# Neumann doubling of an RWKV-7 chunk solver: one matmul over [N^T | S], with the sum taken on VectorE

## The chip, the cores and the metric

One Trainium2 chip, all 8 cores, with the same program on each. A core takes one prompt of 2048 tokens and 16 sample sequences of 8 tokens (128 more tokens), and no core waits for another. The metric is the device time of the slowest core in microseconds (us). A difference of about 2% is what a measurement of this kernel can tell from no change.

## What is computed

A decoder trunk of 4 layers with width 1024. Layers 0 and 2 are "even": a gated short convolution (mixer A) beside RWKV-7 time mixing (mixer B). Layers 1 and 3 are "odd": causal pooling and a spatial-gating MLP. Each layer has one input projection and one output projection. The change lies in mixer B, whose core in the reference is a scan over the tokens, for 8 heads of size 64:

```python
def step(S, inp):
    r_t, w_t, k_t, v_t, kk_t, a_t = inp
    sa = jnp.einsum('bhij,bhj->bhi', S, -kk_t)
    S = (S * w_t[:, :, None, :] + sa[..., None] * (kk_t * a_t)[:, :, None, :]
         + v_t[..., None] * k_t[:, :, None, :])
    return S, jnp.einsum('bhij,bhj->bhi', S, r_t)
```

The kernel replaces the scan by chunks of 128 tokens. Within a chunk the dependence of each token on the earlier ones is a strictly lower triangular 128x128 matrix N, and (I - N)^-1 is needed. Since N^128 = 0, it is the finite product (I + N)(I + N^2)(I + N^4)...(I + N^64), which is built by squaring N and multiplying the running product S.

## The kernel before

Tokens are stored as columns, channels as partitions. A layer works through two token groups: tg0 with two blocks of 512 prompt tokens, and tg1 with two more of them and a block with the 128 sample tokens. In each group an even layer runs norm, the low-rank projection, mixer B, mixer A and the output projection. Mixer B is a list of items: 4 pairs of heads (`pb`) times the blocks of the group. An item of a prompt block has 4 chunks, one of the sample block 1. That makes 17 x 4 chunks in each even layer, 136 in all.

The program is recorded as a list of operations. Each engine gets its own in the order in which they were recorded, and waits on semaphores that `finalize` derives from buffer names: a read waits for the last writer of that name, a write for its last writer and all readers. A name is a whole buffer, so two operations on different parts of one buffer wait for each other. TensorE does not wait for itself.

Python generators set the order. A turn of `run_streams` takes one step of `mixB_chunks` for the current item, and then one step of `mixB_prep` for the next item (projections, exponentials, products: 13 steps). A step of `mixB_chunks` takes one step of `wkv_p2` of the current chunk (4 steps: state in, solve, output, state out) and one step each of up to two `wkv_p1` (11 steps) of this and the following chunks. Three sets of buffers (`st`) rotate among the chunks.

`wkv_p1` transposes the chunk's operands, makes four products masked into `AM` (two `tt` on VectorE), transposes N into `Nping`, lets GpSimd write S = I + N^T, and then runs seven rounds `r` of the series, one in each step, for two heads `hh`. A round of before (L890 to L911) has these parts, each matmul with 128 columns:

- `psa` left half, rounds 1 to 5: `Np` times `NTp`, the next power transposed (2 matmuls).
- `psa` right half, rounds 2 to 7: identity times `Sp`, then `Np` times `Sp` added onto it in PSUM (4 matmuls).
- `psb`, rounds 1 to 6: `NTp` times `Np`, the next power (2 matmuls).
- One ScalarE copy of `psa` into the other of two `NSs` buffers (512 columns in rounds 2 to 5, 256 in the others), and one VectorE copy of `psb` into the other `Nping` (256 columns, rounds 1 to 6).

`wkv_p2` reads the result as `S7`. The trace drops the numbers in names: `NS` is any `NSs` buffer, `Nping` any of those, and `pw` one of four PSUM banks.

Of the kernel before, what the change touches and what calls it, by code (L numbers as in the profile page):

```python
# [6 lines left out]
BF16 = mybir.dt.bfloat16  # L7
AF = mybir.ActivationFunctionType
ALU = mybir.AluOpType
# [5 lines left out]
NS = 16  # L15
# [183 lines left out]
class K:  # L199
# [109 lines left out]
    def build(self):  # L309
        nc = self.nc  # L310
        d = {}
# [69 lines left out]
        self.small = self.sb("small", [128, 64])  # L381
        self.tok3s = [self.sb("tok3_%d" % i, [128, 3, 128], BF16) for i in range(3)]
        self.AMs = [self.sb("AM_%d" % i, [128, 2, 4, 128], BF16) for i in range(3)]
        self.NSs = [[self.sb("NS%d_%d" % (st, i), [128, 2, 2, 128], BF16) for i in range(2)] for st in range(3)]
        self.Npings = [[self.sb("Nping%d_%d" % (st, i), [128, 2, 128], BF16) for i in range(2)] for st in range(3)]
        self.ZT = self.sb("ZT", [64, 2, 2, 128], BF16)
        self.X = [self.sb("X%d" % i, [128, 128], BF16) for i in range(2)]
# [30 lines left out]
        self.segm = cb[:, C_SEGM:C_SEGM + NS]  # L418
        self.rep8 = c[0:8, FO + C_REP8:FO + C_REP8 + 128]

        st0 = B(fbig[:, 0:1024], ("f0", "f1"))
        st1 = B(fbig[:, 2 * FW:2 * FW + 1024], ("f2", "f3"))
        stages = [st0, st1]
        for j in range(17):
            st = stages[j % 2]
# [20 lines left out]
        for tg in TGS:  # L446
            for tbi in tg:
                g0, n, nseg, sl = TBS[tbi]
                rstd = self.norm_rstd(g0, n)
                for c0 in range(0, n, 128):  # L450
# [5 lines left out]
                    st = stages[j % 2]  # L456
# [407 lines left out]
    def wkv_p1(self, st, c, var, PF, KF, PhF, KhF, VF, QRF):  # L864
        cs = slice(c * 128, (c + 1) * 128)
        tok3, AM = self.tok3s[st], self.AMs[st]
        psT = self.pw().bitcast(BF16)
        self.tr(psT[:, 0:128], VF[:, cs], self.identb)
        self.tr(psT[:, 128:256], PhF[:, cs], self.identb)
        self.tr(psT[:, 256:384], KhF[:, cs], self.identb)  # L870
        self.copy("act", tok3.re("p a t -> p (a t)"), psT[:, 0:384])
        yield
        for hh in range(2):
            hp = slice(64 * hh, 64 * hh + 64)
            bank = self.pw()
            self.mm(bank[:, 0:256].re("p (a t) -> p a t", a=2), PF[hp, cs], QRF[hp, :, cs])
            self.mm(bank[:, 256:512].re("p (a t) -> p a t", a=2), KF[hp, cs], QRF[hp, :, cs])
            self.tt("dve", AM[:, hh, :, :].re("p a t -> p (a t)"), bank, self.maskA[var], ALU.mult)
        yield
        psTn = self.pw().bitcast(BF16)  # L880
        for hh in range(2):
            self.tr(psTn[:, hh * 128:(hh + 1) * 128], AM[:, hh, 0, :], self.identb)
        Nping = self.Npings[st]
        Ncur = Nping[0]
        self.copy("act", Ncur.re("p h t -> p (h t)"), psTn[:, 0:256])
        yield
        NSb = self.NSs[st]
        self.tt("pool", NSb[1][:, 1, :, :], AM[:, :, 0, :], self.identb.un(1).bc([128, 2, 128]), ALU.add)
        yield
        for r in range(1, 8):  # L890
            NTp = AM[:, :, 0, :] if r == 1 else NSb[(r - 1) % 2][:, 0, :, :]
            Sp = NSb[(r - 1) % 2][:, 1, :, :]
            Np = Nping[(r - 1) % 2]
            psa = self.pw()
            if r <= 5:
                for hh in range(2):
                    self.mm(psa[:, hh * 128:(hh + 1) * 128], Np[:, hh, :], NTp[:, hh, :])
            if r >= 2:
                for hh in range(2):
                    sx = psa[:, 256 + hh * 128:256 + (hh + 1) * 128]  # L900
                    self.mm(sx, self.identb, Sp[:, hh, :], start=True, stop=False)
                    self.mm(sx, Np[:, hh, :], Sp[:, hh, :], start=False, stop=True)
            if r <= 6:
                psb = self.pw()
                for hh in range(2):
                    self.mm(psb[:, hh * 128:(hh + 1) * 128], NTp[:, hh, :], Np[:, hh, :])
            lo = 0 if r <= 5 else 256
            hi = 512 if r >= 2 else 256
            self.copy("act", NSb[r % 2].re("p a h t -> p (a h t)")[:, lo:hi], psa[:, lo:hi])
            if r <= 6:  # L910
                self.copy("dve", Nping[r % 2].re("p h t -> p (h t)"), psb[:, 0:256])  # L911
            yield

    def wkv_p2(self, st, pb, c, sample, QRF, eL):
        nsg = NS if sample else 1
        wsl = 128 // nsg
        tok3, AM = self.tok3s[st], self.AMs[st]
        S7 = self.NSs[st][1][:, 1, :, :]
        i64 = self.identb[0:64, 0:64]
        for hh in range(2):  # L920
            hp = slice(64 * hh, 64 * hh + 64)
# [20 lines left out]
        for hh in range(2):  # L942
            self.mm(ps[:, hh * 64:(hh + 1) * 64], S7[:, hh, :], Xc[:, hh * 64:(hh + 1) * 64])
        Xn = self.X[1]
# [321 lines left out]
```

How the kernel before makes its waits and increments, by code:

```python
    def finalize(self):  # L58
# [63 lines left out]
            eng = self.eng_obj[o.eng]  # L122
            wd = waited[o.eng]
            req = {}
            for d in o.deps:
                key = id(d.sem)
                if key not in req or req[key][1] < d.semval:
                    req[key] = (d.sem, d.semval)
            for key, (sem, val) in req.items():
                if wd.get(key, 0) >= val:
                    continue
                eng.wait_ge(sem, val)
                wd[key] = val
                n_wait += 1
            ins = o.fn(eng)
            if o.signaled:
                ins.then_inc(o.sem, 16 if o.is_dma else 1)
        for q, h in dma_hist.items():
            eng = self.eng_obj[q]
            last = {}
            for o in h:
                last[id(o.sem)] = o
            for o in last.values():
                eng.wait_ge(o.sem, o.semval)
        return len(ops), n_wait, max(cnt.values())
```

## Time and profile before

| | before |
|---|---|
| two runs, us | 4811.39 and 4847.4, median 4829.4 |
| profiled execution, us | 4812.0 (span of its slowest core 4811.0) |
| spans of the 8 cores | 4764.7 to 4811.0 |
| PE (TensorE matmul) busy | 2787.4 us, 58% |
| DVE (VectorE) busy | 2121.6 us, 44% |
| ACT (ScalarE) busy | 1632.0 us, 34% |
| POOL (GpSimd) busy | 516.6 us, 11% |

A row of the trace names the source line (often that of a helper: L275 is `mm`, L252 the ScalarE `copy`, L254 the VectorE `copy`, L224 `tt`), the engine, the operation, output and inputs. PE busy counts overlapping matmuls of a pipeline at their full length, so it says less than the distance between two starts. "PEclk" and "granted clock" give TensorE's clock as a share of 2.4 GHz; it has two levels, 1.0 (2.4 GHz) and 0.5 (1.2 GHz). The chain of waits follows the work that ended last backwards, from each instruction to what released it.

### The profile page before, as it was taken

To read this page: it belongs to the slowest core of one execution; us is meant where nothing else is said; L and a number is where in the kernel's file an instruction comes from. 1 tells how busy PE (TensorE), PEld (TensorE's weight loads), DVE (VectorE), ACT (ScalarE), POOL (GpSimd) and SP (SyncE) were. 2 spreads that over 40 slices of the span, in tenths; PEclk is the share of its full clock that TensorE was granted. 3 is DMA by queue.
4 is the path that set the end of the run, shared out by engine and by line. 5 is a ranking of instruction groups with operands and counts; after the bars stand their busy time and mean duration, and the time that the engine had idled before them with its cause. 6 is when DMAs were issued, how large, how long until landed. Compare 5 with 4: busy or idle time off the path is not lost.

```text
span 4811.0 us, 57588 instructions; the slowest of 8 cores (4764.7 to 4811.0 us)
## 1 busy us (share of the span) xinstructions
PE 2787.4 (58%) x16905; PEld 1561.2 (32%) x17084; DVE 2121.6 (44%) x4090; ACT 1632.0 (34%) x3853; POOL 516.6 (11%) x569
## 2 busy tenths in 40 slices
PE   5466568465565675644556666746556566564454
PEld 3333333243343432212233333223334343221133
DVE  2455543445545543332345554445554554233233
ACT  2454441344444322121145444244444432212111
POOL 0111111101111110100011111110111111010000
PEclk8566567566556687767756656855555568786776
DMA  4000014010100242314300001401010024231521
GB/s 101 7 3 10 10 18 44 3 10 10 19 10 10 29 55 22 40 15 28 35 7 3 10 10 18 46 1 14 5 18 10 9 30 53 22 40 14 29 34 57
DMA packets 305775, 109.47 MB, mean 23 GB/s; under 512 B 291264, under 2 KB 298048, under 8 KB 305472
## 3 DMA queue, kind: packets, MB, share of 16 engines
q0 software_dynamic: 275280, 73.39, 16.3%
q1 hardware_dynamic: 30192, 32.39, 3.0%
q8 instruction: 148, 2.42, 0.2%
q14 instruction: 155, 1.27, 0.1%
HBM read 163.82 MB, written 15.30 MB: 37 GB/s over the span
## 4 chain that ended last, share of the span: by engine, by line
PE 40%; DVE 22%; ACT 12%; DMA 12%; issue 11%; POOL 1%; DVEq 1%; ACTq 0%; another core or an unknown queue 0%; POOLq 0%; SPq 0%
PE px L275 16%; PE pj L275 11%; PE pw L275 9%; DMA ws<-w_in_even 6%; DVE fbig L224 5%; DVE AM L224 4%; ACT fbig L243 3%; DVE hT L237 2%; DVE fbig L237 2%; ACT NS L252 2%; DMA opool<-fbig 2%; DMA ws<-w_out_odd 2%; ACT L243 2%; DVE Nping L254 1%; PE pw L279 1%
## 5 line engine op out<-in xcount | busy, mean ns | idle before, releaser
L275 PE MATMUL pw<-NS,Nping 128*128 128x128 bf16 x2720 | 537.8, 289 | 230.4 <-ACT NS L252 98.4
L254 DVE CAST Nping<-pw 128x256 bf16<-128x256 f32 x816 | 336.6, 421 | 588.0 <-PE pw L275 344.0
L275 PE MATMUL pj<-hT,ws 128*128 128x512 bf16 (+1 forms) x2008 | 507.1, 403 | 106.8 <-DMA ws<-w_in_even 60.2
L252 ACT CAST NS<-pw 128x512 bf16<-128x512 f32 (+1 forms) x952 | 455.2, 492 | 287.8 <-PE pw L275 271.0
L275 PE MATMUL px<-hT,ws 128*128 128x512 bf16 (+1 forms) x1802 | 444.9, 401 | 90.5 <-DVE hT L237 35.3
L275 PE MATMUL pw<-NS,cb 128*128 128x128 bf16 x1632 | 405.9, 293 | 152.6 <-ACT NS L252 152.4
L275 PEld LDWEIGHTS pw<-NS,Nping 128*128 128x128 bf16 x2720 | 307.4, 127 | 324.5 <-issue 317.2
L224 DVE TENSOR_TENSOR fbig<-fbig 128x512 f32<-128x512 f32 (+5 forms) x504 | 338.9, 672 | 110.5 <-ACT fbig L243 59.1
L275 PEld LDWEIGHTS pj<-hT,ws 128*128 128x128 bf16 x2064 | 201.9, 110 | 346.3 <-issue 236.8
L275 PEld LDWEIGHTS px<-hT,ws 128*128 128x128 bf16 x1856 | 188.9, 109 | 322.2 <-issue 199.6
L243 ACT ACTIVATE fbig<-fbig 128x512 f32<-128x512 f32 (+1 forms) x385 | 218.0, 566 | 207.5 <-DVE fbig L270 97.3
L275 PEld LDWEIGHTS pw<-NS,cb 128*128 128x128 bf16 x1632 | 216.1, 133 | 178.9 <-issue 177.6
L275 PE MATMUL pw<-Nping,NS 128*128 128x128 bf16 x1360 | 268.7, 297 | 0.0
L224 POOL TENSOR_TENSOR NS<-AM,cb 128x256 bf16<-128x256 bf16 x136 | 99.1, 728 | 1011.6 <-DVE AM L224 525.9
L224 DVE TENSOR_TENSOR AM<-pw,cb 128x512 bf16<-128x512 f32 x272 | 186.9, 690 | 38.8 <-PE pw L275 18.0
L243 ACT ACTIVATE b<-xF 128x512 bf16<-128x512 f32 (+1 forms) x200 | 102.4, 557 | 286.7 <-DVE xF L224 208.8
L252 ACT COPY fbig<-pj 128x512 f32<-128x512 f32 (+1 forms) x143 | 72.9, 510 | 334.3 <-PE pj L275 260.3
L252 ACT COPY fbig<-px 128x512 f32<-128x512 f32 (+2 forms) x86 | 47.0, 546 | 397.1 <-PE px L275 243.0
L224 POOL TENSOR_TENSOR b<-fbig 128x512 bf16<-128x512 f32 (+1 forms) x80 | 94.0, 1176 | 801.6 <-DVE fbig L229 473.4
L287 POOL DMA_DIRECT2D ws<-w_in_even x132 | 116.4, 883 | 533.1 <-DMA ws<-w_in_even 421.6
L275 PEld LDWEIGHTS pw<-Nping,NS 128*128 128x128 bf16 x1360 | 162.6, 141 | 0.0
L237 DVE SCALAR_TENSOR_TENSOR fbig<-fbig,prm 128x512 f32<-128x512 f32 (+1 forms) x210 | 145.3, 692 | 21.9 <-DVE fbig L224 0.2
(167 smaller groups left out, 4515.8 us busy)
## 6 DMA issues: line engine op xcount, KB each, us to landing
ws<-w_in_even POOLq DMA_DIRECT2D x132, 256.0 KB, 4.5
ws<-w_in_odd POOLq DMA_DIRECT2D x64, 256.0 KB, 4.4
fbig<-xtok SPq DMA_DIRECT2D x17, 512.0 KB, 4.5
ytok<-fbig SPq DMA_DIRECT2D x17, 512.0 KB, 2.6
ws<-w_out_even POOLq DMA_DIRECT2D x32, 256.0 KB, 4.4
ws<-w_out_odd POOLq DMA_DIRECT2D x32, 256.0 KB, 4.4
Hs<-swkv SPq DMA_DIRECT2D x8, 512.0 KB, 3.3
owkv<-Hs SPq DMA_DIRECT2D x8, 512.0 KB, 2.6
```

What stands on the lines that cost most here:

```text
L224: self.P.op(eng, lambda e: e.tensor_tensor(out=out.ap, in0=a.ap, in1=b.ap, op=op), reads=_nm(a, b), writes=_nm(out))
L237: self.P.op(eng, lambda e: e.scalar_tensor_tensor(out=out.ap, in0=a.ap, scalar=_ap(s), in1=b.ap, op0=op0, op1=op1), reads=_nm(a, s, b), wr ...
L243: self.P.op("act", lambda e: e.activation(out=out.ap, in_=a.ap, func=func, bias=_ap(bias), scale=_ap(scale)), reads=_nm(a, scale, bias), w ...
L252: self.P.op("act", lambda e: e.copy(out=out.ap, in_=a.ap), reads=_nm(a), writes=_nm(out))
L254: self.P.op(eng, lambda e: e.tensor_copy(out=out.ap, in_=a.ap), reads=_nm(a), writes=_nm(out))
L275: self.P.op("pe", lambda e: e.matmul(out.ap, lhsT=lhsT.ap, rhs=rhs.ap, start=start, stop=stop), reads=_nm(lhsT, rhs), writes=_nm(out))
L279: self.P.op("pe", lambda e: e.transpose(out=out.ap, in_=a.ap, identity=ident.ap), reads=_nm(a, ident), writes=_nm(out))
L287: self.P.dma(q, lambda e: e.dma_start(out=_ap(out), in_=_ap(a)), reads=_nm(a), writes=_nm(out))
```

## The change

Each set gets one buffer `BIG` in place of two `NSs`: four blocks, N^T in block 0, zeros in block 1 (from three memsets of VectorE at the start), S in block 2, block 3 unused. From round 2 on a matmul of a head takes N^T and S together as its 256 columns, and the identity matmuls are gone. VectorE adds [0 | S] to `psa` and writes [N^T | S] back in place, 512 columns in each of the rounds 2 to 7. The copy of `psb` in rounds 2 to 6 moves from VectorE to ScalarE. Round 1 keeps its two copies. Rounds 6 and 7 now compute N^T too, which nothing uses.

```diff
-        self.NSs = [[self.sb("NS%d_%d" % (st, i), [128, 2, 2, 128], BF16) for i in range(2)] for st in range(3)]
+        self.BIGs = [self.sb("NS%d" % st, [128, 4, 2, 128], BF16) for st in range(3)]
...
+        for st_ in range(3):
+            self.memset("dve", self.BIGs[st_], 0.0)
...
-        NSb = self.NSs[st]
-        self.tt("pool", NSb[1][:, 1, :, :], AM[:, :, 0, :], self.identb.un(1).bc([128, 2, 128]), ALU.add)
-        yield
+        BIG = self.BIGs[st]
+        NT = BIG[:, 0, :, :]
+        S = BIG[:, 2, :, :]
+        self.tt("pool", S, AM[:, :, 0, :], self.identb.un(1).bc([128, 2, 128]), ALU.add)
+        yield
+        bq = BIG.re("p (q two) h t -> p q two (h t)", two=2)
         for r in range(1, 8):
-            NTp = AM[:, :, 0, :] if r == 1 else NSb[(r - 1) % 2][:, 0, :, :]
-            Sp = NSb[(r - 1) % 2][:, 1, :, :]
+            NTp = AM[:, :, 0, :] if r == 1 else NT
             Np = Nping[(r - 1) % 2]
             psa = self.pw()
-            if r <= 5:
+            if r == 1:
                 for hh in range(2):
                     self.mm(psa[:, hh * 128:(hh + 1) * 128], Np[:, hh, :], NTp[:, hh, :])
-            if r >= 2:
+            else:
+                pv = psa.re("p (a h t) -> p a h t", a=2, h=2)
+                bh = BIG.re("p (q two) h t -> p q two h t", two=2)
                 for hh in range(2):
-                    sx = psa[:, 256 + hh * 128:256 + (hh + 1) * 128]
-                    self.mm(sx, self.identb, Sp[:, hh, :], start=True, stop=False)
-                    self.mm(sx, Np[:, hh, :], Sp[:, hh, :], start=False, stop=True)
+                    self.mm(pv[:, :, hh, :], Np[:, hh, :], bh[:, :, 0, hh, :])
             if r <= 6:
                 psb = self.pw()
                 for hh in range(2):
                     self.mm(psb[:, hh * 128:(hh + 1) * 128], NTp[:, hh, :], Np[:, hh, :])
-            lo = 0 if r <= 5 else 256
-            hi = 512 if r >= 2 else 256
-            self.copy("act", NSb[r % 2].re("p a h t -> p (a h t)")[:, lo:hi], psa[:, lo:hi])
-            if r <= 6:
+            if r == 1:
+                self.copy("act", NT.re("p h t -> p (h t)"), psa[:, 0:256])
                 self.copy("dve", Nping[r % 2].re("p h t -> p (h t)"), psb[:, 0:256])
+            else:
+                self.tt("dve", bq[:, :, 0, :], psa.re("p (a x) -> p a x", a=2),
+                        BIG[:, 1:3, :, :].re("p a h t -> p a (h t)"), ALU.add)
+                if r <= 6:
+                    self.copy("act", Nping[r % 2].re("p h t -> p (h t)"), psb[:, 0:256])
             yield
...
-        S7 = self.NSs[st][1][:, 1, :, :]
+        S7 = self.BIGs[st][:, 2, :, :]
```

The order on TensorE, in the first item of layer 0, where chunk 1 enters round 2 (`NS1_1` is the second `NSs` buffer of set 1, `cb` the identity, `pw1` and `pw2` are `psa` and `psb`, and `pj0` rows belong to the preparation of the next item). Before:

```order
L275 MATMUL pj0<-lora,lora2_s 128x512
L275 MATMUL pw1<-NS1_1,Nping1_1 128x128 x2
L275 MATMUL pw1<-NS1_1,cb 128x128
L275 MATMUL pw1<-NS1_1,Nping1_1 128x128
L275 MATMUL pw1<-NS1_1,cb 128x128
L275 MATMUL pw1<-NS1_1,Nping1_1 128x128
L275 MATMUL pw2<-Nping1_1,NS1_1 128x128 x2
```

And in the changed kernel, at the same place, with round 2 of the other chunk behind it:

```order
L275 MATMUL pj0<-lora,lora2_s 128x512
L275 MATMUL pw1<-NS1,Nping1_1 128x2x128 x2
L275 MATMUL pw2<-Nping1_1,NS1 128x128 x2
L275 MATMUL pw3<-NS2,Nping2_1 128x2x128 x2
L275 MATMUL pw0<-Nping2_1,NS2 128x128 x2
```

Eight matmuls of 128 columns have become two of 256 and two of 128; the preparation's matmuls stand where they stood.

The order on VectorE at that place, from round 1 of the two chunks on (`fbig` and `b3` rows are the preparation of the next item). Before:

```order
L254 CAST Nping1_1<-pw2 128x256
L254 CAST Nping2_1<-pw0 128x256
L254 CAST Nping1_0<-pw2 128x256
L254 CAST Nping2_0<-pw0 128x256
L229 TENSOR_SCALAR fbig<-fbig,prm 128x512
L254 CAST Nping1_1<-pw2 128x256
L254 CAST Nping2_1<-pw0 128x256
L224 TENSOR_TENSOR fbig<-fbig 128x512
```

And in the changed kernel:

```order
L254 CAST Nping1_1<-pw2 128x256
L254 CAST Nping2_1<-pw0 128x256
L224 TENSOR_TENSOR NS1<-pw1,NS1 128x2x256
L224 TENSOR_TENSOR NS2<-pw3,NS2 128x2x256
L229 TENSOR_SCALAR fbig<-fbig,prm 128x512
L224 TENSOR_TENSOR NS1<-pw1,NS1 128x2x256
L224 TENSOR_TENSOR NS2<-pw3,NS2 128x2x256
L224 TENSOR_TENSOR fbig<-fbig 128x512
```

From round 2 on each cast of 256 columns is replaced, in its place, by an addition over 512 columns; round 7, which had no VectorE operation, gets one as well.

## Rows read from the trace of the kernel before

**Rows 1.** Page: the span, busy time by engine, granted clock in 40 slices
```profile
span 4811.0 us, 57588 instructions; the slowest of 8 cores (4764.7 to 4811.0 us)
PE 2787.4 (58%) x16905; PEld 1561.2 (32%) x17084; DVE 2121.6 (44%) x4090; ACT 1632.0 (34%) x3853; POOL 516.6 (11%) x569
PEclk8566567566556687767756656855555568786776
```
**Rows 2.** The four stretches of mixer B: us, busy by engine, granted clock, DMA share
```profile
157.00:697.00 540.00, 329.74 (x2461) 213.72 (x2478) 273.11 (x521) 260.77 (x613) 72.08 (x73) 0.60 0.08 8
910.00:1626.00 716.00, 405.93 (x3206) 264.23 (x3225) 370.33 (x761) 324.21 (x789) 83.86 (x97) 0.60 0.08 11
2443.00:2979.00 536.00, 330.70 (x2471) 214.36 (x2490) 275.50 (x525) 261.62 (x616) 72.61 (x74) 0.60 0.08 8
3185.00:3909.00 724.00, 416.29 (x3198) 269.75 (x3217) 369.28 (x760) 325.34 (x788) 83.78 (x97) 0.58 0.07 11
```
**Rows 3.** Chain of waits: shares by engine (page), by line in those four stretches
```profile
PE 40%; DVE 22%; ACT 12%; DMA 12%; issue 11%; POOL 1%; DVEq 1%; ACTq 0%; another core or an unknown queue 0%; POOLq 0%; SPq 0%
...
by line: PE pw L275 18.0%; issue 13.1%; DMA ws<-w_in_even 10.7%; PE pj L275 8.4%; PE px L275 5.0%; ACT fbig L243 5.0%; DVE AM L224 4.6%; DVE fbig L224 4.2%; ACT NS L252 3.7%; DVE Nping L254 3.5%; ACT L243 3.1%; PE pw L279 2.9%; PE py L275 2
by line: PE pw L275 17.1%; issue 12.1%; PE pj L275 8.5%; DVE AM L224 8.3%; DMA ws<-w_in_even 7.7%; PE px L275 6.5%; DVE fbig L224 6.0%; ACT fbig L243 3.8%; ACT NS L252 3.5%; DVE Nping L254 2.3%; ACT L243 2.1%; PE py L275 2.0%; PE pw L279 2.
by line: PE pw L275 17.4%; issue 13.3%; DMA ws<-w_in_even 10.0%; PE pj L275 8.4%; ACT fbig L243 5.1%; PE px L275 5.0%; DVE AM L224 4.8%; DVE fbig L224 4.7%; ACT NS L252 3.9%; DVE Nping L254 3.6%; ACT L243 3.1%; PE py L275 2.8%; PE pw L279 2
by line: PE pw L275 16.6%; issue 11.8%; PE pj L275 10.2%; DVE AM L224 8.1%; DMA ws<-w_in_even 7.3%; PE px L275 6.7%; DVE fbig L224 5.6%; ACT fbig L243 3.9%; ACT NS L252 3.4%; DVE Nping L254 2.4%; ACT L243 2.1%; PE py L275 2.1%; PE pw L279 2
```
**Rows 4.** Page: groups of the series, xcount | busy, mean ns | idle before
```profile
L275 PE MATMUL pw<-NS,Nping 128*128 128x128 bf16 x2720 | 537.8, 289 | 230.4 <-ACT NS L252 98.4
L254 DVE CAST Nping<-pw 128x256 bf16<-128x256 f32 x816 | 336.6, 421 | 588.0 <-PE pw L275 344.0
L275 PE MATMUL pw<-NS,cb 128*128 128x128 bf16 x1632 | 405.9, 293 | 152.6 <-ACT NS L252 152.4
L275 PE MATMUL pw<-Nping,NS 128*128 128x128 bf16 x1360 | 268.7, 297 | 0.0
L224 DVE TENSOR_TENSOR AM<-pw,cb 128x512 bf16<-128x512 f32 x272 | 186.9, 690 | 38.8 <-PE pw L275 18.0
```
**Rows 5.** Timeline, TensorE: mask matmuls of a chunk, then one round
```profile
410.63 0.61 PE L275 MATMUL pw<-yTa 64*128 64x256 bf16 x4
...
412.61 0.31 PE L275 MATMUL pw<-NS,cb 128*128 128x128 bf16 x1
412.71 0.31 PE L275 MATMUL pw<-NS,Nping 128*128 128x128 bf16 x1
412.82 0.31 PE L275 MATMUL pw<-NS,cb 128*128 128x128 bf16 x1
```
**Rows 6.** Groups by shape: the ScalarE copies of a round
```profile
L252 ACT CAST NS<-pw 128x512 bf16<-128x512 f32 x544 | 313.5, 583 | 198.8 <-PE pw L275 194.0 <-PE pw L279 2.1 <-PE py L275 1.4
L252 ACT CAST NS<-pw 128x256 bf16<-128x256 f32 x408 | 148.4, 370 | 89.0 <-PE pw L275 77.0 <-PE pw L279 8.4
```
**Rows 7.** Operations on `AM` in the first stretch: us, PE, PEld, DVE, POOL
```profile
157.00:697.00 540.00, 59.50 (x370) 30.94 (x370) 41.44 (x60) 23.76 (x30) 0.60 0.08 8
```
**Rows 8.** Timeline, VectorE: a cast and the mask behind it
```profile
432.67 0.42 DVE L254 CAST Nping<-pw 128x256 bf16<-128x256 f32 x1 [1.20 <-PE pw L275]
433.14 1.49 DVE L224 TENSOR_TENSOR AM<-pw,cb 128x512 bf16<-128x512 f32 x2
```
**Rows 9.** Instructions of L254: durations min/median/max, first and last start
```profile
L254 DVE COPY xF<-px x12: 691/692/693, 17.5 to 72.1; 128x512 f32<-128x512 f32 x12
```
**Rows 10.** Two stretches inside one item: us, busy by engine, granted clock
```profile
431.00:446.00 15.00, 11.25 (x88) 7.13 (x87) 6.34 (x14) 7.23 (x20) 1.33 (x2) 0.50 0.00 0
...
456.00:463.00 7.00, 6.86 (x52) 3.47 (x51) 4.57 (x10) 4.07 (x11) 0.00 (x0) 1.00 0.01 2
```

## The prediction

> **What bounds the kernel now.** I read the page's busy shares first [rows 1]: no engine is near its limit, TensorE 58% by a count that lets overlapping matmuls add up, VectorE 44%, ScalarE 34%. The change touches mixer B alone, so I next took the stretches in which `Nping` is worked on [rows 2]. They last 540 + 716 + 536 + 724 = 2516 us, 52% of the span. In them VectorE is busy 1288 us (51%), ScalarE 1172 us (47%). The reader is to see that three engines are loaded about alike and take turns: a round of the series goes from TensorE through a copy to TensorE again, and each engine works strictly in its order, so what stands ahead of a copy delays it. TensorE's granted clock is about 0.60 there: a mix of its levels, mostly 1.2 GHz.
>
> The third view is the chain of waits [rows 3]. For the whole kernel it gives TensorE 40%, VectorE 22% and ScalarE 12%. By line, in the four stretches in turn, with the share times the length:
>
> - matmuls into `pw` (L275): 97 + 122 + 93 + 120 = 433 us
> - ScalarE copies into `NS`: 20 + 25 + 21 + 25 = 91 us
> - VectorE casts into `Nping`: 19 + 16 + 19 + 17 = 72 us
>
> So the series sets the pace for about 600 us, and nothing else is needed to price the change: each engine's saved or added time counts only as far as it lies on this chain.
>
> **Part 1, TensorE does less.** Rounds 2 to 5 (4 x 136 = 544 of them) had 8 matmuls of 128 columns, 1024 columns, and now have 2 x 256 + 2 x 128 = 768. Round 6 had 6 x 128 = 768 and has 768; round 7 had 512 and has 512; round 1 is as it was. So only 256 columns go, in 544 rounds, though 20 of 46 matmuls of each chunk are gone. The tempting sum is 2720 matmuls by their mean of about 290 ns [rows 4], 790 us, and it is wrong, as those durations overlap: the starts stand 0.107 us apart [rows 5], which is 128 columns at 1.2 GHz. At the mean clock of 0.60 [rows 2] 256 columns take 256 / (2400 x 0.60) = 0.178 us, and 544 of that make 97 us. On the chain lies a share of it: the series occupies 136 x 46 x 128 columns = 556 us at that clock and the mask matmuls 136 x 0.61 = 83 us [rows 5], so 433 of 639 us, 68%, are on the chain. Gain: 0.68 x 97 = **66 us**. That the 256 columns come from two places in `BIG` costs nothing that I can see: the mask matmuls read their 256 columns in two pieces as well, and four take 0.61 us [rows 5].
>
> The Trainium skill (TensorE: Matmul & The Clock Gate, Back-to-back issue gap) puts the distance between starts at columns over clock, with only some 2.5 ns more for each matmul at the full clock. By it the 20 dropped instructions themselves are worth at most 136 x 20 x 2.5 ns = 7 us (an estimate from that page), so the sum would be the same by the rule and by the row.
>
> **Part 2, ScalarE does less.** In rounds 2 to 5 its copy shrinks from 583 to 370 ns [rows 6]: 544 x 0.213 = 116 us. Round 6 keeps a copy of 256 columns. Round 7 loses one: 136 x 0.370 = 50 us. Of the 455 us of these copies 91 us (20%) are on the chain. Gain: 0.20 x 166 = **33 us**.
>
> **Part 3, VectorE does more.** In rounds 2 to 6 a cast of 421 ns becomes an addition over 512 columns with one operand in PSUM. Its nearest row is the mask operation, same width, PSUM f32 and SBUF bf16 in, bf16 out: 690 ns [rows 4]. That is 680 x 0.269 = 183 us. Round 7 gets one that had none: 136 x 0.690 = 94 us. Together **277 us more**. Three memsets stand ahead of everything: each is two widths of 512, at 0.69 us [rows 9] under 1.4 us, and VectorE has nothing to do before 17.5 us [rows 9], so they cost nothing; without that cover they would cost 4 us.
>
> How much of the 277 us is on the chain is what the forecast hangs on. The low end is the share of the casts: 72 of 337 us, 21%. The high end is that of the mask operations where no sample block mixes in: 4.6% of 540 = 25 us on the chain, of 41.4 us [rows 7], 60%. VectorE as a whole is between: 22% of 4811 = 1058 of 2122 us, 50% [rows 1, 3]. Two things pull upward from the casts. The masks of one chunk stand right behind the round of the other: the cast ended at 433.09, the mask began at 433.14 [rows 8], and there is only 38.8 us of idle time before all 272 of them [rows 4]; a longer operation there moves the masks, the transposes that wait for them and GpSimd's S. And since the addition writes the buffer that `psb` reads as weights, it waits for `psb` as well: counted from the end of `psa`, a round's result was ready after 0.58 (ScalarE) or 0.21 + 0.42 = 0.63 us (VectorE), and is now ready after 0.21 + 0.69 = 0.90 us, plus semaphores. With TensorE's 0.21 us saved the loop of a lone chunk is about 0.06 us longer than before. I take 45%: 0.45 x 277 = **125 us**.
>
> **Sum.** -66 - 33 + 125 = +26 us on the profiled execution's own 4812, so 4838. The median of the two runs shown, 4829, lies 17 us above that execution, so I forecast 4855. With the ends of part 3 the sum is 0.21 x 277 - 99 = -41 us (4788 in such a median) and 0.60 x 277 - 99 = +67 us (4896).
>
> **Rival A, VectorE's work is hidden: faster.** For it: VectorE is idle for 588 us before the 816 casts, 0.72 us each, mostly for TensorE [rows 4], and is busy only half of the time. Then -99 us remain: 4730, 2.1% less. Against it: that idle time lies before the operation, and the growth comes behind it, where the next round waits.
>
> **Rival B, VectorE becomes the bound: slower.** Its load in mixer B rises from 1288 to 1565 us, 62%, with the preparation's additions queued between the rounds, while TensorE and ScalarE fall. If each round now ends on the addition, the gains of parts 1 and 2 go off the chain, and the 277 us count at 60 to 70%: +166 to +194 us, so 4995 to 5023. It passes +2% (97 us) at a share of 35% where the gains are lost, and at (97 + 99) / 277 = 71% where they stay.
>
> **Rival C, the clock falls: slower.** Inside one item the granted clock is 1.00 for 7 us, where rounds and projections stand close (6.86 us busy), and 0.50 over 15 us, where TensorE works 11.25 us with gaps [rows 10]. Fewer columns and longer waits could take the full level away. TensorE's lines make some 38% of the chain in mixer B, 950 us; a mean of 0.60 is one fifth of the time at the upper level, and all of its columns at half speed would cost up to 0.2 x 950 = 190 us. I price a third of it, 60 us, beside the forecast's 26: 4915, and twice that where it hits harder. The stretches at full clock are made by the projections, which stay, so I give it little.
>
> The rule beside it is the Trainium skill's (TensorE: Matmul & The Clock Gate, Why this matters for your kernels): a TensorE that pauses goes back to the lower clock. [rows 10] agree in direction.
>
> **How the numbers follow.** The forecast has 0.55, with a range of its own from 4788 to 4896. Rival A has 0.15, B 0.22, C 0.08. The range leaves out the outer part of A (below 4750) and the upper part of B: 4750 to 4980. Faster by over 2% (about what a measurement of this kernel can tell from no change) is nearly all of A: 0.13. Slower by over 2% is most of B and the harder half of C, with a little of the forecast: 0.25. The rest, 0.62, is within 2%.
>
> **What would show each step.** Matmul starts 0.107 us apart for 128 columns and 0.213 us for 256 at the lower clock, and 16905 PE instructions down to about 14200 (part 1). ScalarE copies into `Nping` of 0.37 us, its busy time down by 166 us (part 2). Additions into `NS` of about 0.69 us, x816, VectorE busy up by 277 us to about 2400 (part 3). The chain in mixer B should give these additions some 0.45 of their 563 us, and less to `pw` matmuls than 433 us. If their share is under a quarter, A was right; if it is above 0.6 and TensorE's idle time before the rounds is nearly all for VectorE, B; if the granted clock in the four stretches falls below 0.57, C. The forecast is wrong if the addition takes other than 0.69 us, if the mask operations stop following directly behind it, or if the stretches outside mixer B change by more than 10 us.

## The result and the profile after

| | before | changed kernel |
|---|---|---|
| median, us (runs) | 4809.4 (42) | 4828.0 (43) |
| ratio, 95% interval | | 1.0045 (1.0026 to 1.0065) |
| profiled execution, slowest core, us | 4811.0 | 4803.1 |
| four stretches of mixer B, us, median of the 8 cores | 2576 (2571 to 2580) | 2599 (2589 to 2604) |

The change makes the kernel slower by 0.45%, some 22 us. A program on all 8 cores runs in one of two states, and ratios and means over executions are taken here from the faster one, medians from all. One span can't show an effect of this size: outside mixer B the cores of the two profiled executions took 2189 to 2236 and 2187 to 2211 us, more apart than the effect is large. Mixer B alone varies by 9 us from core to core in the kernel before and by 14 us in the changed one, so it is the first ruler for what follows. Its four stretches are measured here from the first copy of transposed tokens to the last matmul into `py`, which is 2577 us on the slowest core of before, a little wider than the 2516 us of [rows 2]. The busy times of that core in those limits (columns as in [rows 2]):

```profile
144.00:704.00 560.00, 342.81 (x2527) 219.37 (x2546) 280.87 (x535) 266.48 (x629) 75.16 (x77) 0.60 0.09 9
905.00:1633.00 728.00, 415.90 (x3299) 270.14 (x3317) 374.06 (x767) 327.49 (x799) 84.74 (x98) 0.59 0.08 12
...
sum 2577.00, PE 1527.55 PEld 985.14 DVE 1309.35 ACT 1188.96 POOL 320.14; mean PE 381.89 PEld 246.28 DVE 327.34 ACT 297.24 POOL 80.04
```

The same view of the changed kernel:

```profile
146.00:712.00 566.00, 329.80 (x1906) 170.94 (x1904) 335.81 (x567) 229.46 (x597) 75.50 (x77) 0.58 0.09 9
903.00:1637.00 734.00, 409.79 (x2597) 224.11 (x2595) 436.26 (x802) 287.59 (x762) 84.60 (x98) 0.57 0.08 11
...
sum 2599.00, PE 1479.18 PEld 790.34 DVE 1543.20 ACT 1034.17 POOL 320.24; mean PE 369.80 PEld 197.58 DVE 385.80 ACT 258.54 POOL 80.06
```

ScalarE lost 155 us of busy time, VectorE gained 234, and the stretches of these two cores grew by 22. Each operation has the length that the forecast gave it: the addition took 687 ns, ScalarE's copy of `psb` 371. The page of the changed kernel, engines and the groups that answer to [rows 4]:

```profile
PE 2739.7 (57%) x14364; PEld 1367.6 (28%) x14364; DVE 2359.5 (49%) x4229; ACT 1478.4 (31%) x3717; POOL 516.6 (11%) x569
L224 DVE TENSOR_TENSOR NS<-pw,NS 128x512 bf16<-128x512 f32 x816 | 551.4, 687 | 378.8 <-PE pw L275 277.6
L275 PE MATMUL pw<-NS,Nping 128*128 128x256 bf16 x1632 | 464.9, 387 | 475.5 <-DVE NS L224 369.1
L252 ACT CAST Nping<-pw 128x256 bf16<-128x256 f32 x680 | 247.2, 371 | 378.1 <-PE pw L275 309.1
L224 DVE TENSOR_TENSOR AM<-pw,cb 128x512 bf16<-128x512 f32 x272 | 185.9, 687 | 32.2 <-PE pw L275 17.6
```

The line to look at is the second group: before a round's matmuls into `psa` TensorE now stands idle for 475 us in all, 369 of them for VectorE's addition. In the kernel before, the same matmuls waited for ScalarE's and VectorE's copies; the view of all waits gave there:

```profile
PE pw L275 <- ACT NS L252: 250.8, 195, 5.3
PE pw L275 <- DVE Nping L254: 92.5, 160, 1.8
```

and now:

```profile
PE pw L275 <- DVE NS L224: 369.1, 347, 5.3
PE pw L275 <- ACT Nping L252: 46.6, 31, 3.7
```

(in total, times, longest, in us). 343 us of waiting for the two copies became 416. The chain of waits in the first two stretches, as [rows 3]:

```profile
by line: PE pw L275 15.0%; issue 13.8%; PE pj L275 10.1%; DMA ws<-w_in_even 9.5%; DVE NS L224 7.3%; PE px L275 6.8%; DVE AM L224 5.5%; DVE fbig L224 3.9%; ACT fbig L243 3.6%; ACT L243 2.9%; PE py L275 2.9%; PE pw L279 2.7%; DVE Hp L237 2.0%
by line: PE pw L275 13.3%; issue 12.4%; PE pj L275 10.6%; DVE AM L224 7.7%; DVE NS L224 7.6%; PE px L275 7.4%; DMA ws<-w_in_even 7.3%; DVE fbig L224 5.4%; ACT fbig L243 4.0%; PE pw L279 2.0%; ACT L243 1.9%; DVE Hs L224 1.7%; PE py L275 1.7%
```

With the other two stretches `pw` matmuls have 373 us of the chain (before 435 in these limits) and the additions 193 us, 35% of their 551.

### The profile page after: what moved, and what is told of

Same layout as the page of the kernel before. It is cut to its first block, busy times and chain, and to the rows that moved or that the text cites. A ratio compares the mean times of both kernels' runs of the same rounds, so it can differ in the third digit from the quotient of the medians.

```text
span 4803.1 us, 52454 instructions; the slowest of 8 cores (4781.5 to 4803.1 us)
## 1 busy us (share of the span) xinstructions
PE 2739.7 (57%) x14364; PEld 1367.6 (28%) x14364; DVE 2359.5 (49%) x4229; ACT 1478.4 (31%) x3717; POOL 516.6 (11%) x569
## 4 chain that ended last, share of the span: by engine, by line
PE 40%; DVE 25%; DMA 12%; issue 11%; ACT 11%; POOL 1%; DVEq 1%; ACTq 0%; POOLq 0%; SPq 0%
PE px L275 17%; PE pj L275 12%; PE pw L275 8%; DMA ws<-w_in_even 5%; DVE fbig L224 5%; DVE NS L224 4%; DVE AM L224 4%; ACT fbig L243 3%; DVE hT L237 2%; DVE fbig L237 2%; DMA opool<-fbig 2%; ACT L243 2%; PE pw L279 1%; DMA ws<-w_out_odd 1%; ACT fbig L252 1%
## 5 line engine op out<-in xcount | busy, mean ns | idle before, releaser
L224 DVE TENSOR_TENSOR NS<-pw,NS 128x512 bf16<-128x512 f32 x816 | 551.4, 687 | 378.8 <-PE pw L275 277.6
L275 PE MATMUL pw<-NS,Nping 128*128 128x256 bf16 x1632 | 464.9, 387 | 475.5 <-DVE NS L224 369.1
L275 PE MATMUL pj<-hT,ws 128*128 128x512 bf16 (+1 forms) x2064 | 520.4, 406 | 88.5 <-DMA ws<-w_in_even 47.9
L252 ACT CAST Nping<-pw 128x256 bf16<-128x256 f32 x680 | 247.2, 371 | 378.1 <-PE pw L275 309.1
L275 PEld LDWEIGHTS pw<-NS,Nping 128*128 128x128 bf16 x1632 | 127.5, 112 | 623.7 <-issue 617.3
L275 PEld LDWEIGHTS pw<-Nping,NS 128*128 128x128 bf16 x1360 | 195.8, 144 | 78.0
L224 DVE TENSOR_TENSOR AM<-pw,cb 128x512 bf16<-128x512 f32 x272 | 185.9, 687 | 32.2 <-PE pw L275 17.6
L275 PE MATMUL pj<-b,cb 128*128 128x512 bf16 (+1 forms) x144 | 72.5, 523 | 153.2 <-DVE b L237 113.7
L237 DVE SCALAR_TENSOR_TENSOR hT<-xF,prm,fbig 128x512 bf16<-128x512 f32 (+1 forms) x160 | 107.4, 671 | 94.0 <-ACT fbig L243 79.1
```

What stands on the lines that cost most here:

```text
L224: self.P.op(eng, lambda e: e.tensor_tensor(out=out.ap, in0=a.ap, in1=b.ap, op=op), reads=_nm(a, b), writes=_nm(out))
L237: self.P.op(eng, lambda e: e.scalar_tensor_tensor(out=out.ap, in0=a.ap, scalar=_ap(s), in1=b.ap, op0=op0, op1=op1), reads=_nm(a, s, b), wr ...
L252: self.P.op("act", lambda e: e.copy(out=out.ap, in_=a.ap), reads=_nm(a), writes=_nm(out))
L275: self.P.op("pe", lambda e: e.matmul(out.ap, lhsT=lhsT.ap, rhs=rhs.ap, start=start, stop=stop), reads=_nm(lhsT, rhs), writes=_nm(out))
```

## The experiments

All give the ratio of the time to the kernel before, with its 95% interval, and the four stretches of mixer B as the median of 8 cores with their range. The stretches come from one profiled execution of each, and a difference of under some 10 us in them is not read. The table sets two things beside them: TensorE's granted clock in the stretches (mean of the 8 cores), and a second ruler, the mean span of the 8 cores over all executions behind the ratio, less that of the kernel before in executions taken beside them, with its standard error.

| version | mixer B, us | clock there | mean span against before, us |
|---|---|---|---|
| before | 2576 | 0.590 | |
| changed | 2599 | 0.577 | the split version stands in |
| TensorE's part alone | 2526 | 0.582 | -44 (4) |
| ScalarE's part alone, rounds 2 to 5 | 2540 | 0.600 | -24 (3) |
| VectorE's part alone, rounds 2 to 6 | 2660 | 0.585 | +91 (6) |
| changed, matmuls split | 2597 | 0.579 | +26 (4) |
| round 7 | 2578 | 0.597 | +2 (4) |
| changed, two named blocks | 2561 | 0.575 | -10 (3) |
| the same, GpSimd's wait put back | 2556 | 0.578 | -28 (3) |
| before, separate names | 2565 | 0.594 | -4 (3) |
| changed, less N^T | 2561 | 0.577 | -26 (3) |
| both edits | 2535 | 0.574 | -32 (3) |
| balanced | 2509 | 0.579 | -60 (3) |
| balanced, S first | 2555 | 0.575 | -18 (3) |

The two rulers agree within some 12 us and not better.

### TensorE's part alone

```diff
-                    self.mm(sx, self.identb, Sp[:, hh, :], start=True, stop=False)
-                    self.mm(sx, Np[:, hh, :], Sp[:, hh, :], start=False, stop=True)
+                    if r >= 6:
+                        self.mm(sx, self.identb, Sp[:, hh, :], start=True, stop=False)
+                    self.mm(sx, Np[:, hh, :], Sp[:, hh, :], start=(r < 6), stop=True)
```

> Part 1 alone, in the kernel before: the two identity matmuls of rounds 2 to 5 are left out (256 of 1024 columns), so S is not accumulated in these rounds and the solve is another one; both copies stay as they are. Theory (additive shares of the chain): 68% of 97 us, so mixer B 66 us shorter (from 2576 to about 2510 us, all cores' stretches), 1.4% of the time. Rival (the copies close the loop, TensorE's saving only turns into waiting for ScalarE and VectorE): under 20 us.

Measured: 0.990 (0.986 to 0.994), mixer B 2526 us (2520 to 2535), 50 less. The rival is out: TensorE's columns are on the critical way even though TensorE is far from full, though for 51% of their 97 us (46% by the second ruler) and not for 68%. TensorE's waits for the two copies rose from 343 to 360 us, so a part of the saving turned into waiting. The sum line of one core has the saving, with VectorE and ScalarE as in the kernel before:

```profile
sum 2524.00, PE 1434.47 PEld 884.21 DVE 1308.40 ACT 1189.21 POOL 320.41; mean PE 358.62 PEld 221.05 DVE 327.10 ACT 297.30 POOL 80.10
```

### ScalarE's part alone, rounds 2 to 5

```diff
-            lo = 0 if r <= 5 else 256
+            lo = 0 if r == 1 else 256
...
+        for st_ in range(3):
+            self.memset("dve", self.NSs[st_][0], 0.0)
```

> Part 2 alone, in the kernel before: in rounds 2 to 5 ScalarE copies only the S half of the product (256 columns for 512), so N^T stays that of an early round and the solve is another one; 116 us of ScalarE time go. Theory: 20% of it, mixer B 23 us shorter. Rival (VectorE's copy, which starts later, is always the one the next round waits for): 0 us. Other rival (ScalarE's queue closes most rounds): 60 us or more.

Measured: 0.996 (0.993 to 0.999), mixer B 2540 us (2530 to 2555), 36 less: 31% of 116 us, between the theory's 23 and the second rival's 60. The second ruler gives 24 less, 21%, which is the theory's value, and the profiled execution had a higher granted clock in the stretches (0.600) than that of the kernel before (0.590). So the first rival is out, and the chain's share of 20% is not shown to be wrong.

### VectorE's part alone, rounds 2 to 6

```diff
-                self.copy("dve", Nping[r % 2].re("p h t -> p (h t)"), psb[:, 0:256])
+                if r == 1:
+                    self.copy("dve", Nping[1].re("p h t -> p (h t)"), psb[:, 0:256])
+                else:
+                    self.copy("dve", self.Npw[st][r % 2], psb.re("p (a x) -> p a x", a=2))
```

`Npw` is the `Nping` buffer together with a spare block.

> Part 3 alone but for round 7, in the kernel before: the VectorE cast of rounds 2 to 6 takes 512 columns for 256 (the second half goes to a spare block; the result stays the same), about 0.69 for 0.42 us, 183 us more on VectorE. TensorE and ScalarE as before. Theory: 45% of it, mixer B 82 us longer (from 2576 to about 2658). Hidden: under 38 us (the casts' own 21%). VectorE the bound: 110 us (60%) up to 183.

Measured: 1.020 (1.015 to 1.025), mixer B 2660 us (2647 to 2672), 84 more; the theory said 82. The second ruler has 91 more. The widened cast is as long as assumed, and TensorE's waits for it have more than doubled, from 92.5 us, while those for ScalarE's fell from 251 to 209:

```profile
L254 DVE CAST Npb<-pw 128x512 bf16<-128x512 f32 x680 | 468.4, 689 | 471.2 <-PE pw L275 308.2 <-PE pw L279 92.7 <-ACT X L252 28.3
```

```profile
PE pw L275 <- DVE Npb L254: 205.5, 274, 1.7
```

183 us of VectorE's time cost 84, 46% (50% by the second ruler). That is the term on which the forecast hung, and for rounds 2 to 6 it stands.

### Are fewer matmuls worth something by themselves?

```diff
-                    self.mm(pv[:, :, hh, :], Np[:, hh, :], bh[:, :, 0, hh, :])
+                    for a in range(2):
+                        self.mm(pv[:, a, hh, :], Np[:, hh, :], bh[:, a, 0, hh, :])
```

> The changed kernel with each matmul of 256 columns split again into two of 128 with the same weights: same columns, 12 more matmuls and weight loads in a chunk, 1632 in all. If columns alone count, no difference to the changed kernel (mixer B 2599 us, plus or minus 8). If fewer instructions are worth something by themselves (weight loads of 0.1 us, issue), it is longer: by up to 1632 x 0.1 us = 163 us if the loads stood in the way. The Trainium skill (TensorE: Matmul & The Clock Gate, Back-to-back issue gap) would make it at most 4 us, an estimate from that page.

Measured: 1.006 (1.003 to 1.009) against the changed kernel's 1.0045, mixer B 2597 us (2591 to 2603) against 2599. No difference. TensorE's timeline of the split kernel and of the changed one, a round each; the start of the next group is 0.39 and 0.37 us behind:

```profile
414.43 0.58 PE L275 MATMUL pw<-NS,Nping 128*128 128x128 bf16 x4 [0.71 <-DVE NS L224]
414.82 0.42 PE L275 MATMUL pw<-Nping,NS 128*128 128x128 bf16 x2
```

```profile
414.54 0.59 PE L275 MATMUL pw<-NS,Nping 128*128 128x256 bf16 x2
414.91 0.42 PE L275 MATMUL pw<-Nping,NS 128*128 128x128 bf16 x2
```

Fusing into a wide matmul, by itself, gains nothing here; dropping the identity's columns does.

### Round 7

```diff
-            self.copy("act", NSb[r % 2].re("p a h t -> p (a h t)")[:, lo:hi], psa[:, lo:hi])
+            if r == 7:
+                self.copy("dve", NSb[1].re("p a h t -> p (a h t)"), psa)
+            else:
+                self.copy("act", NSb[r % 2].re("p a h t -> p (a h t)")[:, lo:hi], psa[:, lo:hi])
```

> Round 7 alone, in the kernel before: its copy moves from ScalarE (256 columns, 0.37 us) to VectorE, 512 columns wide (0.69 us; only the S half is used, the result stays the same). By the shares that the first runs gave (VectorE 46%, ScalarE 31%): +0.46 x 94 - 0.31 x 50 = +27 us, mixer B from 2576 to 2603 us, that is all of what the change costs (+23). Rival (round 7 closes no loop of the series, so it is hidden): under 8 us. Other rival (it stands straight ahead of the solve that waits for S7): 0.32 us of longer copy for each of 136 chunks and more, over 43 us.

Measured: 1.002 (0.999 to 1.006), mixer B 2578 us (2570 to 2582), 2 more. The second ruler has 2 more as well. This expectation, and with it the prediction's price for round 7, was wrong: moved to VectorE and almost doubled, the last copy of a chunk costs next to nothing. TensorE's waits for the two copies stayed at 350 us, where they were 343, which fits the rival: no further round waits for it. The ratio's interval alone reaches up to 27 us, and the clock in these stretches was 0.597 for 0.590, so a cost of some 10 us is not ruled out.

The four parts give -50 - 36 + 84 + 2 = 0 us by the stretches and -44 - 24 + 91 + 2 = +25 us, give or take 9, by the second ruler; the change costs 22 to 26. The sum alone can't tell whether a term is missing. But one difference between the two kernels is in none of the four parts, and it can be tried by itself.

### The wait that a shared name adds

In the kernel before, ScalarE's copy of `psa` could start as soon as `psa` was done. The addition writes in place, into the buffer that the `psb` matmuls read, so it waits for them. This version alternates N^T between blocks 0 and 1 of the same buffer, with zeros in block 2 and S in block 3, and gives each a name:

```diff
+        self.BIGs = [[B(b.ap[:, 0:4:3], ("NTa%d" % st, "SS%d" % st)), B(b.ap[:, 1:4:2], ("NTb%d" % st, "SS%d" % st)),
+                      B(b.ap[:, 2:4], ("SS%d" % st,)), B(b.ap, ("NTa%d" % st, "NTb%d" % st, "SS%d" % st))] for st, b in enumerate(self.BIGs)]
...
-                self.tt("dve", bq[:, :, 0, :], psa.re("p (a x) -> p a x", a=2),
-                        BIG[:, 1:3, :, :].re("p a h t -> p a (h t)"), ALU.add)
+                self.tt("dve", nxt.re("p a h t -> p a (h t)"), psa.re("p (a x) -> p a x", a=2),
+                        BIG[2].re("p a h t -> p a (h t)"), ALU.add)
```

> The changed kernel with N^T in two blocks by turns and a name for each, so that the addition no longer waits for the two psb matmuls that read N^T (0.21 us at the lower clock); order, widths and columns as they are. If that wait closes rounds (the addition is on the chain some 285 times in mixer B): up to 60 us less than the changed kernel's 2599, I expect about 20. Rival (VectorE is late for another reason, its own queue): no difference.

Measured: 0.998 (0.994 to 1.002), mixer B 2561 us (2552 to 2577), 38 less than the changed kernel, from waits alone: no operation became shorter. First the timeline of the changed kernel, then that of this version, at the same place of the program:

```profile
433.10 0.58 PE L275 MATMUL pw<-NS,Nping 128*128 128x256 bf16 x2 [1.68 <-ACT ZT L252]
433.48 0.42 PE L275 MATMUL pw<-Nping,NS 128*128 128x128 bf16 x2
434.07 0.69 DVE L224 TENSOR_TENSOR NS<-pw,NS 128x512 bf16<-128x512 f32 x1 [1.12 <-PE pw L279]
```

```profile
428.40 0.59 PE L275 MATMUL pw<-NS,Nping 128*128 128x256 bf16 x2 [1.68 <-ACT ZT L252]
428.78 0.42 PE L275 MATMUL pw<-Nping,NS 128*128 128x128 bf16 x2
429.17 0.69 DVE L224 TENSOR_TENSOR NS<-pw,NS 128x512 bf16<-128x512 f32 x1 [0.91 <-PE pw L275]
```

VectorE is idle in both. It starts 0.39 us after `psa` ended (433.68) in the first and 0.18 us after it (428.99) in the second: the difference is the two `psb` matmuls. The same holds over the whole trace. Of the 816 additions some 250 find VectorE idle for over 0.3 us; their median start is 0.389 us after `psa` in the changed kernel and 0.176 us here. TensorE's waits for the addition fell from 369.1 us in 347 to

```profile
PE pw L275 <- DVE NS L224: 324.0, 253, 5.4
```

The split of names takes a second dependence away: in round 1 ScalarE's copy of N^T no longer waits for GpSimd's S. So it was put back:

```diff
-            NT = B(nxt.ap[:, 0], nxt.names[0])
+            NT = B(nxt.ap[:, 0], nxt.names if r == 1 else nxt.names[0])
```

> The previous version with two N^T blocks (mixer B 2561 us) differs from the changed kernel in a second thing: ScalarE's copy of N^T in round 1 no longer waits for GpSimd's S, as they have different names. Here this wait is back and all else stays. If the 38 us came from the wait for psb: 2561 again. If they came from GpSimd's S: 2599. No wait of ScalarE for GpSimd's S shows among the changed kernel's waits, so I expect 2561.

Measured: 0.994 (0.991 to 0.997), mixer B 2556 us (2550 to 2565). GpSimd's S has no part in it; the 38 to 43 us are those of the wait for `psb`. By the second ruler they are 36 and 54, counted from the +26 of the split kernel, which has the columns and waits of the changed one. The clock is not behind them: it was 0.575 and 0.578 in the two versions and 0.577 in the changed kernel. Without this wait the change makes the kernel faster, by 0.6% in this version, clear of noise, and by 0.2% in the first, which is not clear of it. So the wait decides whether the change costs anything. The twin of it, the kernel before with separate names for N^T and S in its odd buffer:

> The same question in the kernel before: the two halves of the NS buffer of the odd rounds (N^T and S) get a name each, nothing else. If the name kept ScalarE or TensorE waiting for GpSimd's S there: mixer B under 2565 us. I expect 2576, no difference.

Measured: 1.000 (0.997 to 1.003), mixer B 2565 us (2559 to 2573). The time and the second ruler say no difference, the stretches say 11 us less. That shows how far one profiled execution can be off: the clock in it was 0.594 for 0.590, which would go with about half of the 11 us by the slope given under rival C below. The rest is open.

### Taking away what nobody reads

```diff
+            elif r >= 6:
+                for hh in range(2):
+                    self.mm(psa[:, 256 + hh * 128:256 + (hh + 1) * 128], Np[:, hh, :], S[:, hh, :])
...
+                if r >= 6:
+                    self.tt("dve", S.re("p h t -> p (h t)"), psa[:, 256:512], S.re("p h t -> p (h t)"), ALU.add)
+                else:
```

> The changed kernel without the N^T of rounds 6 and 7, which nothing uses: two matmuls of 128 columns for two of 256, and an addition of 256 columns (0.42 us) for 512. VectorE 73 us less (x 0.46 = 34), TensorE 272 x 0.178 = 48 us less (x 0.51 = 25): mixer B 2540 us, 59 less than the changed kernel and 36 less than before. Rival (the late rounds are hidden): 2590 or more.

Measured: 0.994 (0.991 to 0.997), mixer B 2561 us (2555 to 2571), 38 less where 59 were expected. If VectorE's part of round 7 counts for nothing, as measured above, the expectation is 25 + 17 = 42 us; if TensorE's columns of round 7 count for nothing either, it is about 30. The run doesn't tell these apart. TensorE's waits for the additions did not fall (369.4 us, where they were 369.1), so the gain is not in them. The narrow additions take 419 ns each:

```profile
L224 DVE TENSOR_TENSOR NS<-pw,NS 128x256 bf16<-128x256 f32 x272 | 112.8, 419 | 79.6 <-PE pw L275 70.5 <-PE pw L279 5.6 <-PE px L275 1.8
```

Both edits together:

> The two edits that helped the changed kernel together: N^T in two named blocks (was worth 38 us) and no N^T in rounds 6 and 7 (was worth 38 us). If they are independent: mixer B 2599 - 76 = 2523 us, 53 less than before. If both only shorten the same wait (rounds 6 and 7 without N^T no longer wait for psb either, which is 136 of the 680 waits for it, and a wait taken away twice counts once): 2530 to 2545.

Measured: 0.994 (0.992 to 0.996), mixer B 2535 us (2528 to 2545), 64 less than the changed kernel where 38 + 38 = 76 would be independent. That fits a part that both take away and that counts once. But the ratio is no better than those of the run before this one and of the one with the wait for GpSimd put back, 0.994 each, and the second ruler has this version only 4 us ahead of the latter, no more than its error. So it is not shown that the second edit adds anything to the first.

### A version that beats both

From the measured shares: keep VectorE's work narrow, share no buffer, compute nothing in vain. ScalarE copies N and N^T, VectorE adds S in a buffer of its own:

```diff
+            if r <= 6:
+                psb = self.pw()
+                for hh in range(2):
+                    self.mm(psb[:, hh * 128:(hh + 1) * 128], NTp[:, hh, :], Np[:, hh, :])
+                if r <= 5:
+                    for hh in range(2):
+                        self.mm(psb[:, 256 + hh * 128:256 + (hh + 1) * 128], Np[:, hh, :], NTp[:, hh, :])
+            if r >= 2:
+                psa = self.pw()
+                for hh in range(2):
+                    self.mm(psa[:, hh * 128:(hh + 1) * 128], Np[:, hh, :], S[:, hh, :])
+            if r <= 6:
+                hi = 512 if r <= 5 else 256
+                self.copy("act", nxt.re("p a h t -> p (a h t)")[:, 0:hi], psb[:, 0:hi])
+            if r >= 2:
+                self.tt("dve", Sf, psa[:, 0:256], Sf, ALU.add)
```

> A version meant to beat both: psb holds N and N^T together and ScalarE copies both (512 columns, 0.58 us, rounds 1 to 5; 256 in round 6), psa holds S alone and VectorE adds it in place (256 columns, about 0.42 us, rounds 2 to 7), no identity matmuls, psb first. Against before: TensorE 1536 columns less in a chunk, 145 us (x 0.51 = 74), ScalarE 22 us less (x 0.31 = 7), VectorE the same: mixer B 2495 us, about 1.7% of the time. Rival (with both copies of N on ScalarE its queue closes the rounds): over 2540 us.

Measured: 0.989 (0.985 to 0.994), mixer B 2509 us (2496 to 2514), 67 less than before where 81 were expected. The second ruler has 60 less. It is the fastest version here, 1.1% faster than before and, by the ratio of the two ratios, 1.5% faster than the changed kernel. What a round waits for now is ScalarE:

```profile
L252 ACT CAST NN<-pw 128x512 bf16<-128x512 f32 x680 | 390.0, 584 | 160.4 <-PE pw L275 155.5 <-PE pw L279 0.4 <-ACT Hb L252 0.2
L275 PE MATMUL pw<-NN 128*128 128x128 bf16 x2448 | 361.8, 293 | 316.9 <-ACT NN L252 305.4 <-DVE SS L224 7.7
L224 DVE TENSOR_TENSOR SS<-pw,SS 128x256 bf16<-128x256 f32 x816 | 335.8, 420 | 537.2 <-PE pw L275 426.2 <-PE pw L279 67.1 <-PE px L275 30.0
```

That the order within a round matters for the same reason was tried by putting the S matmuls first:

> The version with both copies of N on ScalarE and S alone on VectorE (mixer B 2509 us), but with the matmuls of S ahead of those of N and N^T in each round. The copy of N then starts 256 columns (0.21 us at the lower clock) later in 544 + 136 rounds. If that copy closes rounds (its lines make 113 us of the chain, some 200 copies): up to 43 us longer, I expect 2535. If TensorE's order within a round doesn't matter: 2509.

Measured: 0.997 (0.994 to 1.000), mixer B 2555 us (2548 to 2563), 46 more for 0.21 us of delay in a round, a little over the bound of 43 (some 41 more by the second ruler). Here the matmuls whose result closes the loop belong first.

## Why the prediction came out as it did, point by point

- **The direction and the size of the change.** Forecast was +26 us on one execution, 4855 in a median of 4829, +0.54%. Measured is +0.45%, mixer B +22 to +23 us. The level of 4855 was 27 us too high: 20 us of it because the two runs shown had a median of 4829, and 42 runs have one of 4809, the rest because the effect was sized too large. The profiled execution's 4812 was close to that; the 17 us that I added to get from it to the median of two were noise taken for a level. I also called 2% about the least that a measurement can tell, and put most of the chance within it; with some 40 runs on each side 0.45% is told clearly.
- **Part 1, TensorE: sized too large.** 66 us were forecast, 50 measured alone (44 by the second ruler). The columns and the distance of starts were right, the 68% share of the chain was not. In the run with TensorE's part alone its waits for the two copies rose by 17 us: a column on the chain that goes is partly replaced by waiting for a copy. (PE instructions came out at 14364, not 14200, as the trace of the kernel before lacks some matmul records: its weight loads number 17084, and 2720 are gone.)
- **Part 2, ScalarE: near.** For rounds 2 to 5 the forecast had 23 of its 33 us; 36 were measured in the stretches and 24 by the second ruler.
- **Part 3, VectorE: the step that failed.** "0.45 x 277 = 125 us" holds for rounds 2 to 6 (0.45 x 183 = 82, measured 84 and 91) and not for round 7, whose 0.45 x 94 = 42 us, less some 10 for ScalarE's part of it, measured 2. And the wait for `psb` stood in the text only as a reason for 45%. It got no term of its own, and it is worth 38 to 43 us. The two errors are of one size and opposite sign, so that the sum came out near the truth is in part luck. What the runs show in place of this step: the work moved between the engines about pays for itself, or nearly so, and with the wait taken away the change is no slower than the kernel before (0.998 and 0.994). What makes it slower is that the addition writes a buffer that TensorE still reads. The account doesn't close: with the wait as a term the parts give -50 - 36 + 84 + 2 + 38 = 38 us by the stretches and some 60 to 80 by the second ruler, for a change of 22 to 26. So 15 to 50 us of overlap between the parts remain, which no run here resolves.
- **Part 3, VectorE's busy time.** The operations that the change touches did take 816 x 0.687 - 680 x 0.421 = 274 us more, as forecast. Busy time in mixer B rose by 234 only, and ScalarE's fell by 155, not 166: it counts overlapping records once, and the preparation's operations on VectorE took some 15 us less over the kernel.
- **Rivals A and B.** A, hidden: no, 183 us on VectorE cost 84. B, VectorE the bound: in part. TensorE's waits for a round's copies are now nearly all for VectorE (369 of 416 us), but the additions hold 35% of their time on the chain, under the 60% set for it and under the 45% of the forecast.
- **Rival C, the clock: its direction came.** The granted clock in the stretches fell from 0.590 to 0.577, not below the 0.57 set for it. What that goes with can be read inside the profiled executions, where 8 cores run the same program at slightly different clocks: a core whose clock in the stretches was 0.001 lower took 1.5 us longer in them (14 executions taken together, correlation -0.76). An estimate from that is some 20 us for the fall of 0.013, almost as much as the change costs. The clock is not a term to be added to the others, since the same gaps that cost time may lower it, and no run changed the clock alone. How much of the 22 us it holds, and how much of the 16 us missing in part 1, stays open. That the wait decides whether the change costs anything does not hang on it, as the versions with and without the wait have the same clock.
- **The signs of being wrong.** The addition takes 0.69 us, and the mask operations still follow directly: 32.2 us of idle time ahead of 272 of them, where it was 38.8 in the kernel before. The third sign did show: outside mixer B the cores took 2198 us in the median after 2225, 27 less where 10 were allowed. But the two versions of the kernel before that changed only round 7 or names took 2195 and 2202 us there. So the profiled execution of the kernel before was long in that part, and it is not the change.

## What to carry to other kernels

Where three engines at half load hand work around in order, price an edit by what each engine's time costs, and measure that cost one engine at a time: here 1 us of TensorE's columns, ScalarE's or VectorE's time in the rounds was worth 0.46 to 0.51, 0.21 to 0.31 and 0.46 to 0.50 us. Treat every wait that an in-place write adds as a term of its own, and look for work whose result closes no loop: moving the copy of round 7 to VectorE and almost doubling it cost next to nothing. A wide matmul was no gain over two narrow ones with the same columns; columns that were not computed were. And before a difference of 20 us in one profiled execution is read, compare the granted clocks of the two.

## What was not expected of the hardware

Where VectorE's only open condition was a matmul group, it started its operation 0.176 us after the group's modelled end, the same to 1 ns in the middle half of some 250 cases. The addition of a PSUM and an SBUF operand cost on VectorE what a plain cast of the same width did: 687 against 689 ns for 512 columns, 419 against 421 ns for 256.
